# Edges of attention: evictions between scaled products, norms around the last output projection, first two gate/up units chunk by chunk

### What is the reference?

```
S, D = 2048, 1024; 16 heads of 64; D_FF = 2816; 2 layers, sub-layers: FFN, mixer, FFN
mod = (silu(c) @ mod_w[layer] + mod_b[layer]).reshape(B, 3, 3, D)
h, g = rmsnorm(x, norm_g) * (1 + scale) + shift, 1 + gate
x = x + 0.5 * g * ((silu(h @ w_g) * (h @ w_u)) @ w_down)      # FFN before and behind the mixer
# mixer of layer 0, stick-breaking attention:
z = q k^T / 8;  log_keep = log_sigmoid(-z) (strictly causal);  later = sum of log_keep over later keys
o = exp(log_sigmoid(z) + later) @ v;   x = x + g * (o @ w_o)
# mixer of layer 1: RG-LRU block; at the end one rmsnorm
```

### What was edited?

The evictions at the start of attention are put between the scaled products, two after every second one. The modulation vectors of the later sub-layers are computed in the third last step of attention instead of behind the last projection. The squares and sum of block 0's norm come ahead of the last projection, which uses three banks instead of four; VectorE alternates its update and the scaled product of block 0, and ScalarE the shift of block 0 and the squares of block 1. The sum of block 1's norm comes after the first tile of the FFN, its inverse root, scaled products and shifts after the second. The first eight slots of that FFN half are reordered: four tiles of block 0 (two units), then four of block 1.

```diff
@@ -119,11 +119,24 @@
         SLOTS += [("down", _g, _o, _t) for _o in range(KD) for _t in range(2)]
     else:
         SLOTS += [("down", _g, _o, _t) for _t in range(2) for _o in range(KD)]
-LAST_UP = [max(i for i, s in enumerate(SLOTS) if s[:2] == ("up", g)) for g in range(3)]
+CHUNKWISE = ((0, 1, 0),)
+
+
+def slots_of(run):
+
+    if run not in CHUNKWISE:
+        return SLOTS
+    return [("up", 0, pu, cc, t) for t in range(2) for pu in range(2) for cc in range(2)] + SLOTS[8:]
 
 
 def tile_no(g, pu, cc, t):
     return (GROUPS[g][0] // 2 + pu) * 4 + 2 * t + cc
+
+
+def tile_two_before(run, n):
+
+    order = [tile_no(*slot[1:]) for slot in slots_of(run) if slot[0] == "up"]
+    return order[order.index(n) - 2] if order.index(n) >= 2 else None
 
 
 
@@ -209,11 +222,7 @@
             p += [("PE", (at,), ("mod", 0, u)), ("DVE", (at,), ("mod", 0, u))]
         p += [("DVE", (47,), ("mod_gate", 0, 1))]
     if run == (0, 1, 0):
-        p += [("DVE", (-1,), (kind, ml, sub)) for ml, sub in ((0, 2), (1, 0), (1, 1), (1, 2)) for kind in ("mod_scale", "mod_gate")]
-        p += [("ACT", (-1,), ("sq", 0, 2, 0, part)) for part in range(4)]
-        p += [("PE", (-1,), ("sum", 0, 2, 0)), ("ACT", (-1,), ("inv", 0, 2, 0))]
-        p += [("ACT", (-1,), ("sq", 0, 2, 1, part)) for part in range(4)] + [("PE", (-1,), ("sum", 0, 2, 1))]
-        p += scaled_pieces(0, 2, 0, (-1,), None) + [("ACT", (-1,), ("inv", 0, 2, 1))] + scaled_pieces(0, 2, 1, (-1,), None)
+        p += [("PE", (0,), ("sum", 0, 2, 1)), ("ACT", (1,), ("inv", 0, 2, 1))] + scaled_pieces(0, 2, 1, (1,), None)
         p += norm_pieces(0, 2, 2, (14, 17.5, 21, 24.5), 29, 30, 33, 2) + norm_pieces(0, 2, 3, (44, 47.5, 51, 54.5), 59, 60, 63, 2)
     if run not in ((0, 0, 0), (0, 1, 0)):
 
...
@@ -701,7 +711,7 @@
             l, f, hf = run
             sub = 2 * f
             beside_run(run, -1)
-            for s, slot in enumerate(SLOTS):
+            for s, slot in enumerate(slots_of(run)):
                 if slot[0] == "up":
                     g, pu, cc, t = slot[1:]
                     n = tile_no(g, pu, cc, t)
@@ -709,14 +719,15 @@
                     wait_unit(unit)
                     wg, wu = wview(unit, 0, KD, 256), wview(unit, KD * 256, KD, 256)
                     hc = cols(2 * hf + t)
-                    if n >= 2:
-                        q.wait_ge(sig["silu_set"], (*run, n - 2))
+                    before = tile_two_before(run, n)
+                    if before is not None:
+                        q.wait_ge(sig["silu_set"], (*run, before))
                     for k in range(KD):
                         q.wait_ge(sig["h_set"], (l, sub, 2 * hf + t, k) if k < KD - 1 else (l, sub, 2 * hf + t))
                         ins = mm(banks[n % 2][:], wg[:, k, cc * 128:(cc + 1) * 128], hT[:, k, hc], k == 0, k == KD - 1)
                     ins.then_inc(sig["gate_up_mm"].sem, sig["gate_up_mm"].mark((*run, n)))
-                    if n >= 2:
-                        q.wait_ge(sig["act_set"], (*run, n - 2))
+                    if before is not None:
+                        q.wait_ge(sig["act_set"], (*run, before))
                     for k in range(KD):
                         ins = mm(banks[2 + n % 2][:], wu[:, k, cc * 128:(cc + 1) * 128], hT[:, k, hc], k == 0, k == KD - 1)
                     ins.then_inc(sig["up_mm"].sem, sig["up_mm"].mark((*run, n)))
@@ -865,13 +876,14 @@
             o_mm(last)
             wait_unit(("wo", 1))
             wo = wview(("wo", 1), 0, 4, D)
+            norm_sum(banks[0], 0, 2, 0)
             q.wait_ge(sig["E_set"], last)
             q.wait_ge(sig["o_set"], (3, 1, NT - 1))
             for o in range(KD):
-                if o >= 4:
-                    q.wait_ge(sig["x_set"], ("wo", 1, o - 4, NT - 1))
+                if o >= 3:
+                    q.wait_ge(sig["x_set"], ("wo", 1, o - 3, NT - 1))
                 for k in range(4):
-                    ins = mm(banks[o % 4], wo[:, k, o * 128:(o + 1) * 128], oT[:, k, cols(NT - 1)], k == 0, k == 3)
+                    ins = mm(banks[1 + o % 3], wo[:, k, o * 128:(o + 1) * 128], oT[:, k, cols(NT - 1)], k == 0, k == 3)
                 ins.then_inc(sig["wo_mm"].sem, sig["wo_mm"].mark(("wo", 1, o, NT - 1)))
 
         for run in RUNS:
@@ -1062,6 +1075,13 @@
                     sp_op(i + 1, 1)
             q.wait_ge(sig["w_set"], len(STEPS) - 1)
             q.wait_ge(sig["o_mm"], max(i for i in range(len(STEPS)) if i % 3 == 2))
+            for part in range(4):
+                square(0, 2, 0, part)
+            inv_root(banks[0], 0, 2, 0)
+            for k in range(KD):
+                shifted(0, 2, 0, k)
+                if k % 2:
+                    square(0, 2, 1, k // 2)
 
         q.wait_ge(sig["consts_in"], 0)
         act(cact[:], sm[:, O_C:O_C + KD], AF.Silu, "cact_set", 0)
@@ -1237,9 +1257,9 @@
                     resid(l, 2 * f, BANK["down", l, f, g, o, tt], o, tt, ("f", l, f, g, o, tt))
                 beside_run(run, s)
 
-        def side(i):
-
-            for n, p, last_part in SIDE[i]:
+        def side(i, lots=slice(None)):
+
+            for n, p, last_part in SIDE[i][lots]:
                 if not last_part:
                     continue
                 job = JOBS[n][0]
@@ -1286,14 +1306,17 @@
                     q.wait_ge(sig["side_mm"], ("wo", 0, KD - 1, qc))
                 done(h.tensor_copy(out=oT[:, hg % 2 * 2 + hp, cols(qc)], in_=banks[7]), "o_set", (hg, hp, qc))
 
-            for k in range(KD):
-                scaled(0, 1, 2, k)
-            side(-2)
-            for k in range(KD):
-                scaled(0, 1, 3, k)
-            side(-1)
+            for t in (2, 3):
+                for k in range(KD):
+                    scaled(0, 1, t, k)
+                    if k % 2:
+                        side(t - 4, slice(k - 1, k + 1))
             for i in range(len(STEPS)):
                 odd_op(i)
+                if i == len(STEPS) - 3:
+                    for l, sub in ((0, 2), (1, 0), (1, 1), (1, 2)):
+                        mod_scale(l, sub)
+                        mod_gate(l, sub)
                 if i > 0 and i - 1 == LAST[STEPS[i - 1][:3]]:
                     o_out(i - 1)
                 if i > 0:
@@ -1306,7 +1329,8 @@
             for o in range(KD):
                 q.wait_ge(sig["wo_mm"], ("wo", 1, o, NT - 1))
                 q.wait_ge(sig["x_set"], ("wo", 0, o, NT - 1))
-                resid(0, 1, o % 4, o, NT - 1, ("wo", 1, o, NT - 1))
+                resid(0, 1, 1 + o % 3, o, NT - 1, ("wo", 1, o, NT - 1))
+                scaled(0, 2, 0, o)
 
         q.wait_ge(sig["consts_in"], 0)
         done(h.tensor_scalar(out=fgs, in0=fgs, scalar1=float(np.sqrt(D)), scalar2=None, op0=ALU.mult),
```

More of the change, by code:

```diff
@@ L264 @@
 assert [p[1:] for run in RUNS for s in range(-1, len(SLOTS)) for p in PLAN[run]["ACT", s] if p[0] == "sq"] == \
-    [(*n, part) for n in NORMS if n not in ((0, 1, 3),) for part in range(4)]
+    [(*n, part) for n in NORMS if n not in ((0, 1, 3), (0, 2, 0), (0, 2, 1)) for part in range(4)]
 def first_col(qc, kp):
@@ L459, in weight_uses @@
             uses.append((("wo", 1), ("wo_mm", ("wo", 1, KD - 1, NT - 1))))
+        slots = slots_of(run)
         for s in range(-1, len(SLOTS)):
-            if s >= 0 and SLOTS[s][0] == "up":
-                g, pu, cc, t = SLOTS[s][1:]
+            if s >= 0 and slots[s][0] == "up":
+                g, pu, cc, t = slots[s][1:]
                 uses.append((("gu", l, f, hf, g, pu), ("up_mm", (*run, tile_no(g, pu, cc, t)))))
             elif s >= 0:
-                g, o, t = SLOTS[s][1:]
+                g, o, t = slots[s][1:]
                 uses.append((("down", l, f, hf, g, o // 4), ("down_mm", (l, f, g, o, 2 * hf + t))))
```

### What did one profiled run look like?

How to read it: one execution, slowest core, us unless ns; L and a number is a source line. 1 busy time by engine, 2 the same in 40 slices (tenths; PEclk the granted TensorE clock), 3 DMA queues, 4 the chain that set the end, 5 groups by cost and what they waited for, 6 DMA issues and landing times.

```text
span 3030.2 us, 41839 instructions; the slowest of 8 cores (3018.7 to 3030.2 us)
## 1 busy us (share of the span) xinstructions
PE 2870.2 (95%) x14768; PEld 1261.3 (42%) x14768; DVE 1562.0 (52%) x1807; ACT 1510.6 (50%) x1827; POOL 113.8 (4%) x219
## 2 busy tenths in 40 slices
PE   3999999899999998889999999999999999999998
PEld 1444444344443432334444444444444444444443
DVE  1323323688889887854233233234655645555324
ACT  3231311699999999954132122126565566545112
POOL 0000000000000000000000000000000000000000
PEclk9999999999999999989999999999999999999999
DMA  9663543033331332023434343533335333244433
GB/s 186 126 126 71 103 84 57 15 63 53 60 71 22 57 63 43 15 42 70 79 71 78 72 77 70 106 71 70 62 56 91 63 70 66 49 75 96 105 72 89
DMA packets 33320, 220.81 MB, mean 73 GB/s; under 512 B 3680, under 2 KB 3808, under 8 KB 11360
## 3 DMA queue, kind: packets, MB, share of 16 engines
q0 software_dynamic: 30960, 201.21, 37.2%
q1 hardware_dynamic: 2160, 16.93, 1.6%
HBM read 410.93 MB, written 8.39 MB: 138 GB/s over the span
## 4 chain that ended last, share of the span: by engine, by line
PE 83%; ACT 7%; issue 4%; DVE 3%; DMA 2%; DVEq 0%; ACTq 0%; POOL 0%; SPq 0%; POOLq 0%
PE bank L627 83%; ACT nrm L888 2%; DMA early<-mod_w 1%; DVE nrm L1125 1%; ACT e_sb L888 1%; ACT hT L888 1%; ACT L888 1%; ACT gelu L888 1%; DVE xT L1130 1%; DMA xT<-x 1%; ACT sp_sb L888 0%; ACT sg L888 0%; DVE onT L1116 0%; ACT ra L888 0%; ACT bank L888 0%
## 5 line engine op out<-in xcount | busy, mean ns | idle before, releaser
L627 PE MATMUL bank<-hT,wslot 128*128 128x512 bf16 x6144 | 1372.1, 381 | 22.8 <-ACT sg L888 17.3
L627 PEld LDWEIGHTS bank<-hT,wslot 128*128 128x128 bf16 x6144 | 594.6, 98 | 759.8 <-issue 71.6
L888 ACT ACTIVATE sg<-bank 128x512 f32<-128x512 f32 x352 | 208.7, 595 | 963.7 <-PE bank L627 963.1
L1228 DVE TENSOR_TENSOR actT<-bank,sg 128x512 bf16<-128x512 f32 x352 | 242.2, 690 | 849.7 <-PE bank L627 645.9
L627 PE MATMUL bank<-actT,wslot 128*128 128x512 bf16 x2816 | 621.1, 380 | 1.2 <-DVE xT L1130 1.1
L1130 DVE SCALAR_TENSOR_TENSOR xT<-bank,gsc,xT 128x512 f32<-128x512 f32 x512 | 378.6, 748 | 309.5 <-PE bank L627 306.2
L627 PEld LDWEIGHTS bank<-actT,wslot 128*128 128x128 bf16 x2816 | 275.3, 98 | 336.7 <-issue 8.9
L888 ACT ACT_TABLE_LOAD x126 | 161.7, 1283 | 155.6 <-PE bank L627 135.6
L1279 DVE TENSOR_TENSOR e_sb<-e_sb,nrm 128x2048 bf16<-128x2048 f32 x87 | 199.4, 2292 | 57.8 <-ACT nrm L888 57.1
L888 ACT ACTIVATE e_sb<-bank 128x1024 f32<-128x1024 f32 x194 | 198.3, 1022 | 18.1 <-PE bank L627 16.2
L888 ACT ACTIVATE hT<-nrm,sm 128x512 bf16<-128x512 f32 x192 | 132.1, 720 | 73.1 <-DVE nrm L1125 73.1
(11 more groups left out here) (86 smaller groups left out, 1898.5 us busy)
## 6 DMA issues: line engine op xcount, KB each, us to landing
wslot<-ffn_w_gu POOLq DMA_DIRECT2D x88, 1024.0 KB, 7.9
wslot<-ffn_w_down POOLq DMA_DIRECT2D x32, 1024.0 KB, 7.8
wslot<-mod_w POOLq DMA_DIRECT2D x24, 1024.0 KB, 7.9
early<-mod_w POOLq DMA_DIRECT2D x12, 1024.0 KB, 17.1
wslot<-ffn_w_down POOLq DMA_DIRECT2D x16, 768.0 KB, 6.3
xT<-x SPq DMA_DIRECT2D x4, 2048.0 KB, 16.3
out<-onT SPq DMA_DIRECT2D x6, 1024.0 KB, 4.4
wxb<-lru_w_in POOLq DMA_DIRECT2D x10, 512.0 KB, 5.7
```

The lines of the kernel that those rows point to most:

```text
L627: return h.matmul(out, lhsT=lhsT, rhs=rhs, start=first, stop=final, skip_group_check=skip)
L888: h.activation(out=out, in_=in_, func=func, **kw).then_inc(sig[name].sem, sig[name].mark(key))
L1228: done(h.tensor_tensor(out=actT[:, 2 * pu + cc, cols(t)], in0=banks[2 + n % 2][:], in1=sgs[n % 2][:], op=ALU.mult), "act_set", (*run, n))
```

### How fast was the old version?

| | |
|---|---|
| median of 3 runs | 3031.25 us (lowest 3028.73) |
| the profiled execution | 3031.75 us, span 3030.2 us (cores 3018.7 to 3030.2) |
| PE busy | 2870.2 us, 95% |
| DVE busy | 1562.0 us, 52% |
| ACT busy | 1510.6 us, 50% |
| chain that ended last | PE 83%, ACT 7%, issue 4%, DVE 3%, DMA 2% |
| attention in the trace | about 540 to 1319 us |

### What happened to the run time?

The kernel needs nearly the same time, 0.37% less.

The changed kernel takes 3020.5 us (median of 7 runs, lowest 3017.86) where the kernel before takes 3031.25 us: 10.75 us less, ratio 0.9963 with a 95% interval of 0.9949 to 0.9978. That is a gain clear of noise and far under 2%.

A forecast was written before the change was run, and what follows sets the result against it. TensorE, busy 95% of the span, was taken to bound the kernel, leaving only idle stretches at attention's two edges. Start 4.1 us plus end net 3 us gave 7 us off 3031.25: 3024 us, range 3018 to 3030.

The forecast's parts named there:

- Start: Start of attention: evictions after every second scaled product bring the first exponential from 569.12 to about 565, 4.1 us won.
- both waits for the qT eviction: Start of attention: TensorE's waits of 3.56 and 4.39 us for the VectorE eviction behind eight scaled products nearly go.
- the norm's chain becomes the limit: Start of attention: the VectorE/ScalarE chain of norms, lengthened by the evictions, then limits the first exponential.
- the price of the evictions: Start of attention: evictions lengthen the VectorE/ScalarE chain of norms by 3.1 us for each block.
- Modulation products: Third last step of attention: moved into a step with VectorE busy 13.61 of 15.50 us, they delay the last step about 2 us.
- Norm around the projection: End of attention: projection starts 2 us later, update and scaled product alternate at 1.47 us, block 0's last chunk some 4 us earlier.
- the feared loss: End of attention: rival where TensorE stays at half clock through projection, sum and first tiles, giving 3033 us; no separate chance given.
- Slot order: First FFN tiles: four tiles of block 0 instead of two cover the second norm; TensorE resumes at 1347, 6.9 us more work done.

### Why was the prediction right, and where its terms were off?

The forecast was 3024 us (3018 to 3030), a gain of 7 us; the measured median is 3020.5 us, a gain of 10.75 us (ratio 0.9963, interval 0.9949 to 0.9978). Way and range held, the size was too small.

**Main cause.** More than half of the gain is the start of attention, where evictions no longer stand behind eight scaled products; the rest comes with the changed end, where what counts is that the first norm's work is drawn around the last projection. The evictions between scaled products alone took the stretch from the first scaled product of block 2 to the first exponential from 28.3 to 22.5 us, mean of eight cores, and that kernel ran in 3024.87 against 3031.57 us. With that part undone and all else changed the ratio was 0.9981 (0.9969 to 0.9994). In the changed kernel the end's own stretch, from the last weight product of attention (on VectorE) to the first down update of the FFN, falls from 89.4 to 85.3 us, while attention's inside, from the first exponential to that weight product, grows by 1.8 us.

**Start: right mechanism, undersized.** The forecast said that both waits for the qT eviction nearly go (3.56 and 4.39 us, of which 0.18 and 0.62 us for an eviction are left) and that the norm's chain becomes the limit (it did). It gave 4.1 us; 5.8 came. The products that waited are not those of the third and fourth block, as the forecast had it: they are the v products of the first and second, behind whose q eviction the scaled products of the third and fourth stood. The term that was mis-sized is the price of the evictions, taken as 3.1 us for each block on the chain. Block 3's chain of scaled products and shifts grew from 7.25 us (556.67 to 563.92) only to 8.07 us (552.63 to 560.70), so 0.8 us. A pair of scaled products came every 1.67 us, of which VectorE needs 1.33, as two operations on it start 0.66 us apart where their records last 0.75 us; the rest it waited for ScalarE, since there are two buffers. An eviction of q or k takes 0.60 us of it and two of v take 0.66 us, so each lot lengthened its pair by 0.26 to 0.31 us, and the last lot stands behind the last scaled product, where it delays nothing. Mean of the cores, of the 5.8 us some 5.7 lie behind block 3's last shift (5.6 us from it to the exponential before, none after), 0.9 ahead of block 3's first scaled product, and 0.8 are paid back in between. A part of this is the clock: behind the first wait 24 v products took 4.08 to 5.28 us, with a granted clock of 0.50 on the slowest core, and with evictions in between 2.78 us at 1.00. In the kernel with the old start and the new end, four cores had them in 2.78 us behind the same wait, and the stretch took 27.1 us there and 27.4 to 29.0 us on the other four.

**Modulation products: right, and a loss.** The forecast held that twelve tiny operations, harmless where they stood (under 1 us), would cost about 2 us in a full step of attention. Attention's inside grew by 1.8 us. With them moved into VectorE's wait behind the last eviction it was 738.8 us, as before the change, and that kernel ran in 3017.56 us. The 13.61 us of 15.50 that the forecast gave for the third last step start inside that step and run on into the wait behind attention; in the step itself (1293.8 to 1298.7) VectorE is busy 4.78 of 4.90 us.

**Norm around the projection: right path, one pace too slow.** The forecast had the projection start 2 us later than before; it started 4.67 us after the last weight product instead of 2.72. It had update and scaled product alternate every 1.47 us; they did every 1.32 us, 8 x 0.15 = 1.2 us less. Block 0's last shift ended 17.35 us after the last weight product on all eight cores, where it had been 22.95 us on six and 24.64 on two. Moving the squares and the sum of block 0 ahead of the projection is worth 3.6 us (88.4 us in the end's stretch with them ahead and no alternation, 92.0 with them behind), and alternating updates with scaled products another 3.1 us (85.3).

**Clock: the feared loss did not come.** The forecast's strongest way to a slower kernel (3033 us) was that paced sums would leave TensorE at its lower clock through the projection. In all five kernels with the sum ahead of it the projection's first products came 0.22 us apart on all 40 cores. Without it TensorE stood still 1.95 us, and in three such kernels 8 of 24 cores took 8.75 us for 32 products, 1.7 us over the 7.07 of the other 16, which is some eight products at 1.2 instead of 2.4 GHz; in the kernel before it was two cores of eight, so this alone is worth 0.4 us on the mean. From the last weight product to TensorE's resumption the granted clock was 0.84 or 0.85 on all cores before, and 1.00 on four and 0.93 to 0.95 on four after. The Trainium skill, "TensorE: Matmul & The Clock Gate", section "What's actually happening", describes the slow clock as the default state and activity as what releases it; the projections agree with that.

**Slot order: the step that failed.** The forecast credited the end's gain to four tiles of block 0 instead of two in front of the second norm, "6.9 us more work". The arithmetic came true and the attribution did not. The second norm starts only after tile two, so TensorE resumes 36.7 us after the last weight product instead of 30.2: it pays 6.5 us for those 6.9. With the old slot order and the norm of block 1 ahead of the first tile, all else changed, the kernel took 3020.59 us against 3020.5. With the new order but the norms behind the projection, the end took 92.0 us, more than the 89.4 before the change, with a 5.90 us wait for the first shifts. One cost of the new order is seen in the trace: ScalarE goes silu, Ln/Exp, silu and loads three tables of 1.28 us from 1300 to 1345 us, where the kernel before loads one. Here is the second of them.

```profile
1323.86 0.60 ACT L900 ACTIVATE sg<-bank 128x512 f32<-128x512 f32 x1 [2.94 <-PE bank L637]
1324.47 1.28 ACT L900 ACT_TABLE_LOAD   x1
...
1325.77 0.58 ACT L900 ACTIVATE bank<-bank 128x512 f32<-128x512 f32 x1
```

The Trainium skill, "ScalarE: Activation LUTs", section "What ACT_TABLE_LOAD costs", gives about 1283 ns for a load, as the records show here, and a drain of some 1380 ns beside it; the load at 1324.47 starts 0.01 us behind the end of the silu and is followed by the next operation 1.30 us later, so in this place no such drain is seen.

**Left open.** The rest of the kernel, from the first down update on, took 1630.9 us before and 1628.8 after. With all of the change but one part, or with one part of it altered, it took 1629.5 to 1630.1, and with the start edge alone 1632.5. Since this last kernel is the same there as the kernel before and yet differs by 1.6 us, whether any of the 2.1 us hangs on the change stays open.

### What carries over to other kernels?

Put short evictions between the operations of a two-buffer chain: while its partner engine sets the pace they cost a fraction of their length (0.8 us for the 1.9 us of them that stood in the chain), and they free the engine that waits for them. A norm's squares and sum fit into the wait for the last eviction ahead of a final projection; with them there no core of 40 started it at the lower clock, and without them 8 of 24 did. Put tiny operations where their engine waits and not into a full step (nothing against 1.8 us). Ask of a reordering that covers a wait whether what is waited for also starts later: here it did, and 6.9 us of covering work bought nothing.

### What was not expected of the hardware?

Equal work took one of two times on different cores of the same run. In the kernel before, TensorE resumed 33.70 to 33.72 us after the last weight product on six cores and 35.39 or 35.40 us on two; in the changed kernel 35.90 us on four, about 37.6 on three, and 37.06 on one. Before, the difference is the projection, 7.07 us on the six and 8.75 on the two; after, the four cores at 35.90 us show a granted clock of 1.00 up to there and the others 0.93 to 0.95. At the start, 24 products took 4.35 us on one core and 5.28 us on another. The difference is how many products behind a wait still ran at 1.2 GHz. So a gap read from one core can be off by 1.7 us, as much as one term of this prediction: the slowest core, from which the forecast was read, was one of the two. The Trainium skill, "TensorE: Matmul & The Clock Gate", section "What's actually happening", says that the number of slow products at a kernel's start varies between runs of one kernel; here the number behind a wait varies between the cores of one run.
